# Expert rows by index instead of whole blocks, results of the tails by index, and no rows of zeros

## The chip, the cores and the metric

The kernel runs on the 8 cores of one Trainium2 chip. Each core takes a quarter of one of the two sequences: 2048 tokens of its own, and 130 more (the 16 meta tokens or the tokens ahead of its own) that the short convolution and the attention window need. The time is that of the slowest core in device microseconds, as the median of several runs.

## The reference

A trunk of two layers with 1024 features. Layer 0 is a gated short convolution and then a mixture of 32 experts; layer 1 is a sliding-window attention over shared keys and values and then a second mixture of 32 experts; a final normalization follows. What matters here is the mixture:

```python
# a group of 8 experts by argmax, then the best 2 of its 8 experts
combine = ...                       # (T, 32), two nonzero weights per token
for e in range(N_EXPERTS):
    hdn = jax.nn.silu(t @ w_gate[e]) * (t @ w_up[e])          # 1024 -> 256
    out = out + (hdn * combine[:, e:e + 1]) @ w_down[e]       # 256 -> 1024
```

The kernel computes only the two chosen experts of each token. With 2176 tokens in layer 0 and 2048 in layer 1, an expert gets 136 and 128 rows on average, but unevenly.

## The kernel before

**Stages.** The convolution with norm and router (`phase_conv`, 0 to about 395 us of core 7), a `barrier` in which the tables of overflow slots are made (`overflow_dve`, `overflow_pe`), the experts of layer 0 (`phase_moe(0)`, to about 787), keys, values, attention and the second router (`phase_stream`, to about 1205), a second barrier, the experts of layer 1 (`phase_moe(1)`, about 1245 to 1585) and the final stage (`phase_final`).

**Slots.** The router gives every (token, choice) a slot of a table `xs` in device memory, where POOL scatters the token's normalized bf16 row (line 160). Expert e has 128 main slots (rows 128 e on), 32 tail slots (rows 4096 + 32 e on), 160 in all (`CAP`); what exceeds these goes to overflow slots behind. Results lie in `ys` in the same slots, in f32, and are gathered back by slot. Since most experts don't fill their slots, one transfer of zeros fills the first 5120 rows of `xs` in the convolution (line 684, from `zrow`, whose clearing is line 845); the first scatter waits for it (semaphore "zero", line 531).

**Units of work.** `SEQS` sets a fixed order: m0 m1 o0 o1 m2 o2 m3 o3 and so on, 32 main units (one expert with its 128 + 32 slots) and 33 or 31 overflow units of 128 slots. An overflow unit's expert is known only at run time, so its rows (`xo`) and weights (`wo`, into `wov` or a fourth part of `arena`) are gathered by index tables `o_rx` and `o_rw`; indices out of bounds are skipped, and most overflow units are empty. Core 7 has one that is not, o0, in each layer; on core 6 all are empty.

**TensorE** (`moe_pe`) runs, for unit k: the first two products of unit k+1 (`GU_pe`, line 1066), the transposition of the rows of unit k+3 (`XT_pe`, line 1029), then the last product of unit k (`DN_pe`, line 1090). A main unit's last product is two parts: the 128 main rows, then the 32 tail rows (four matmuls of 512 columns, 32 rows of PSUM). ScalarE copies the tails' result to `yh` (line 1133), VectorE the main one to `ym`.

**Transfers.** SP's hardware queue (q1) loads the main rows of an expert (`xg`, line 950, three buffers), the tails of four experts at once (`xh`, line 948), stores `ym` and `yh`, and loads the weights of about half the experts, which POOL had copied as bf16 to `wb` in idle times (`load_copied`, line 627). POOL's software queue (q0) loads the other experts' weights with a cast from f32 to bf16 (`load_w`, line 621, part 0 the first two matrices, part 1 the last), gathers `xo` and `wo` (line 156), and scatters `yo`. Each queue's instructions are in program order on their engine, each behind its waits. At the start of an expert stage VectorE clears `wov` (line 1187), POOL clears five `xo`.

Of the kernel before, what the change touches and what calls it, by code (L numbers as in the profile page):

```python
# [6 lines left out]
F32 = mybir.dt.float32  # L7
# [16 lines left out]
NE = 32  # L24
# [18 lines left out]
for _k, _n in (("base", 32), ("rest", 32), ("delta", 32), ("turn", 32), ("w4", 4), ("w32", 32), ("thr", 1), ("i32", 32), ("one32", 32),  # L43
               ("p", 1)):
    CST[_k] = (NCST, _n)
    NCST += _n
# [38 lines left out]
SOFT = {"x", "win", "wout", "zero", "sc", "sd", "cp", "w", "xo", "wo", "yo", "wk", "wv", "ya", "yb", "cs", "tab", "wq", "woa", "fy", "wx"}  # L85
# [5 lines left out]
def build_program():  # L91
# [31 lines left out]
    with ExitStack() as es:  # L123
# [66 lines left out]
        o_rx = [sb(es, "o_rx%d" % i, [128, NOV[i]], I32) for i in range(2)]  # L190
        o_rw = [sb(es, "o_rw%d" % i, [128, NOV[i]], I32) for i in range(2)]
# [5 lines left out]
        def cc(k):  # L197
# [3 lines left out]
        c_base, c_rest, c_delta, c_turn, c_w4, c_w32, c_thr, c_i32, c_one32, c_p = [  # L201
            cc(k) for k in ("base", "rest", "delta", "turn", "w4", "w32", "thr", "i32", "one32", "p")]
# [296 lines left out]
        def dispatch_pool(l, d, i, B):  # L499
# [25 lines left out]
            for b in range(nb):  # L525
# [4 lines left out]
                if l == 0 and bb == 0:  # L530
                    pool.wait_ge(S("zero"), 16)
# [4 lines left out]
        def overflow_room(l, room):  # L536
# [4 lines left out]
            for k, n in (("onesf", 128), ("cum", 32), ("le", 32), ("lc", 32), ("ce", 32), ("ej", 1), ("cp", 1), ("bj", 1), ("cn", 1), ("hi", 1),  # L541
                         ("b128", 1), ("t1", 1), ("t2", 1), ("four", 4), ("diag", 4 * NOV[l]), ("iv", NOV[l]), ("at", NOV[l]), ("aw", NOV[l])):
# [12 lines left out]
        def overflow_dve(l, room):  # L555
# [12 lines left out]
            V(nc.vector.memset(O["onesf"], 1.0))  # L568
            dve.wait_ge(S("ovp"), 2 * l + 1)
# [34 lines left out]
            V(nc.vector.tensor_copy(out=o_rx[l][:], in_=O["iv"]))  # L604
            nc.vector.tensor_copy(out=o_rw[l][:], in_=O["aw"]).then_inc(S("table"), 1)
# [47 lines left out]
        def phase_conv():  # L653
            with ExitStack() as st:
                w_out = sb(st, "w_out", [128, NCH, D], BF16)
                cw = sb(st, "cw", [128, 8, 3], F32)
                zrow = sb(st, "zrow", [128, D], BF16)
# [16 lines left out]
                def conv_sp():  # L674
# [5 lines left out]
                    for i in range(2):  # L680
                        nc.sync.dma_start(out=es32[i], in_=sinkrow_d[i:i + 1, :]).then_inc(S("tab2"), 16)
                    sp.wait_ge(S("zrow"), 1)
                    sp.wait_ge(S("win7"), 16)
                    nc.sync.dma_start(out=xs[0:32 * CAP, :].rearrange("(a p) d -> p a d", p=128),
                                      in_=zrow[:].bitcast(U16).unsqueeze(1).to_broadcast([128, 32 * CAP // 128, D])).then_inc(S("zero"), 16)
# [157 lines left out]
                def conv_dve():  # L843
                    dve.wait_ge(S("cw"), 16)
                    nc.vector.memset(zrow[:], 0.0).then_inc(S("zrow"), 1)
# [61 lines left out]
        def phase_moe(l):  # L907
            with ExitStack() as st:
# [7 lines left out]
                xg = [sb(st, "xg%d" % i, [128, D], BF16) for i in range(3)]  # L916
# [6 lines left out]
                yh = [sb(st, "yh%d" % i, [T2, D], F32) for i in range(2)]  # L923
# [19 lines left out]
                def load_x(e):  # L943
                    g = gm(l, e)
                    if e % 4 == 0:
                        gh = e // 4 + 8 * l
                        sp.wait_ge(S("turn"), turn_id[("h", l, e // 4 - 2)] + 1 if e >= 8 else 0)
                        nc.sync.dma_start(out=xh[gh % 2][:].bitcast(U16), in_=xs[4096 + e * T2:4096 + e * T2 + 128, :]).then_inc(S("xh%d" % (gh % 2)), 16)
                    sp.wait_ge(S("turn"), turn_id[("m", l, e - 3)] + 1 if e >= 3 else 0)
                    nc.sync.dma_start(out=xg[g % 3][:].bitcast(U16), in_=xs[e * 128:(e + 1) * 128, :]).then_inc(S("xg%d" % (g % 3)), 16)  # L950

                def moe_sp():
                    for name, n in rows_landed(l):
                        sp.wait_ge(S(name), n)
                    for e in range(3):
                        load_x(e)
                    for k in range(K):
                        for kk in (0, 1, 2, 3) if k == 0 else (k + 3,):
                            if kk < K and seq[kk][0] == "m" and seq[kk][1] + 3 < NE:
                                load_x(seq[kk][1] + 3)  # L960
                        kind, i = seq[k]
                        if kind == "m":
# [9 lines left out]
                            sp.wait_ge(S("y67"), G0 + k + 1)  # L972
# [939 lines left out]
```

## Time and profile before

| What | Value |
|---|---|
| median of 3 runs | 1698.37 us (1697.28 to 1701.19) |
| profiled execution | 1685.41 us; the span of its slowest core, 7, is 1683.7 us |
| TensorE (PE) busy | 1246.9 us, 74% of the span |
| VectorE (DVE), ScalarE (ACT), GpSimd (POOL) | 820.9, 726.3 and 606.6 us |
| device memory read, written | 566.11 and 163.58 MB |
| chain that ended last | PE 40%, DMA 26%, DVE 16%, issue 10% |

The profile is of one execution. The span runs from the first to the last instruction of a core; the engines' busy times overlap. The chain goes back from the last instruction to whatever released each step, so its shares say what the end waited for, summed over stages that have different limits.

### The profile page before, as it was taken

What the parts mean: (1) busy time and instruction counts of PE and PEld (TensorE: products, weight loads), DVE (VectorE), ACT (ScalarE), POOL (GpSimd) and SP (SyncE); (2) the same over time, 40 slices, a digit from 0 to 9 for tenths busy, and PEclk for the clock granted to TensorE, in tenths of its full rate; (3) what the DMA queues carried; (4) which work ended last, traced back from release to release, by engine and by line L of the source; (5) the groups of instructions that cost most, each with busy time, mean ns of one, the idle gap of its engine ahead of it and who ended that gap; (6) DMA issues with size and microseconds to landing.
All of it is one profiled execution on the core that took longest, in us unless ns stands there. A gap on an engine that the chain in (4) does not pass through costs nothing.

```text
span 1683.7 us, 33942 instructions; the slowest of 8 cores (1639.9 to 1683.7 us)
## 1 busy us (share of the span) xinstructions
PE 1246.9 (74%) x11496; PEld 962.3 (57%) x11496; DVE 820.9 (49%) x1989; ACT 726.3 (43%) x1134; POOL 606.6 (36%) x819
## 2 busy tenths in 40 slices
PE   3899899982588687785378888887628788887453
PEld 2797688862466566564245566664526566665342
DVE  2466567754123222222468888887433232222278
ACT  2454344432233233333457767777213333333353
POOL 3010323334333234232255455452343333332372
PEclk9899899985799899898599999998659999989765
DMA  9999798794789999896999966656947999999695
GB/s 164 229 164 201 146 141 123 126 183 117 167 210 244 215 204 256 189 238 198 274 146 161 165 144 142 104 101 113 196 130 200 241 246 247 247 242 243 206 327 195
DMA packets 109260, 319.30 MB, mean 190 GB/s; under 512 B 36702, under 2 KB 47326, under 8 KB 98036
## 3 DMA queue, kind: packets, MB, share of 16 engines
q0 software_dynamic: 58224, 176.54, 60.9%
q1 hardware_dynamic: 50868, 140.59, 24.5%
q8 instruction: 96, 1.57, 0.4%
q14 instruction: 72, 0.59, 0.1%
HBM read 566.11 MB, written 163.58 MB: 433 GB/s over the span
## 4 chain that ended last, share of the span: by engine, by line
PE 40%; DMA 26%; DVE 16%; issue 10%; ACT 4%; POOL 2%; DVEq 1%; another core or an unknown queue 0%; ACTq 0%; SPq 0%; POOLq 0%
PE psb L1066 11%; DMA sb_wov<-wcat,sb_o_rw 9%; DMA sb_arena<-wcat,sb_o_rw 6%; PE psb L725 6%; PE psb L1090 6%; PE psb L399 3%; DMA ys<-sb_yh 3%; PE psb L1415 3%; PE psb L1029 2%; PE psb L737 2%; PE psb L1466 2%; DMA sb_arena<-w_in 2%; DVE sb_rp L1593 1%; DMA sb_QQ<-wq 1%; PE psb L310 1%
## 5 line engine op out<-in xcount | busy, mean ns | idle before, releaser
L1175 DVE TENSOR_TENSOR sb_hd<-psb,sb_sil 128x256 bf16<-128x256 f32 (+1 forms) x128 | 58.6, 458 | 468.0 <-PE psb L1066 424.7
L725 PE MATMUL psb<-sb_xnA,sb_arena 128*128 128x256 bf16 (+1 forms) x1728 | 206.4, 282 | 21.3 <-DVE sb_xnA L829 12.2
L725 PEld LDWEIGHTS psb<-sb_xnA,sb_arena 128*128 128x128 bf16 x1728 | 170.8, 104 | 46.3 <-issue 23.2
L1090 PE MATMUL psb<-sb_arena,sb_hd 128*128 128x512 bf16 (+1 forms) x644 | 168.6, 393 | 5.4 <-ACT sb_yh L1133 4.3
L1066 PEld LDWEIGHTS psb<-sb_xT,sb_arena 128*128 128x128 bf16 x2048 | 142.0, 98 | 26.9 <-issue 26.0
L1066 PE MATMUL psb<-sb_xT,sb_arena 128*128 128x160 bf16 x2048 | 154.2, 234 | 1.4 <-ACT sb_sil L1123 0.9
L1133 ACT ACTIVATE sb_yh<-psb 32x1024 f32<-32x1024 f32 x64 | 64.8, 1013 | 190.7 <-PE psb L1090 165.0
L156 POOL DMA_INDIRECT sb_xo<-xs,sb_o_rx x64 | 65.6, 1025 | 186.5 <-PE psb L1029 158.7
L1066 PE MATMUL psb<-sb_xU,sb_wov 128*128 128x128 bf16 x992 | 77.0, 249 | 63.7 <-DMA sb_wov<-wcat,sb_o_rw 63.5
L1114 ACT ACTIVATE sb_xT<-psb 128x1024 bf16<-128x1024 bf16 x64 | 65.4, 1024 | 133.1 <-PE psb L1029 126.9
L1066 PE MATMUL psb<-sb_xU,sb_arena 128*128 128x128 bf16 x1056 | 73.0, 234 | 63.2 <-DMA sb_arena<-wcat,sb_o_rw 56.8
L1123 ACT ACTIVATE sb_sil<-psb 128x256 f32<-128x256 f32 (+1 forms) x128 | 52.6, 411 | 153.1 <-PE psb L1066 148.8
L1066 PEld LDWEIGHTS psb<-sb_xU,sb_wov 128*128 128x128 bf16 x992 | 71.9, 114 | 76.9 <-issue 75.8
L1066 PEld LDWEIGHTS psb<-sb_xU,sb_arena 128*128 128x128 bf16 x1056 | 68.0, 106 | 77.2 <-issue 75.8
L1090 PEld LDWEIGHTS psb<-sb_arena,sb_hd 128*128 128x128 bf16 (+1 forms) x644 | 55.6, 100 | 76.9 <-issue 41.3
L160 POOL DMA_INDIRECT xs<-sb_xr,sb_slot x66 | 67.7, 1025 | 86.8 <-DVE sb_slot L495 47.8
L156 POOL DMA_INDIRECT sb_y<-ys,sb_slot x66 | 75.8, 1149 | 43.2 <-PE psb L1477 22.6
L1415 PE MATMUL psb<-sb_xb,sb_arena 128*128 128x256 bf16 (+1 forms) x656 | 80.9, 278 | 13.9 <-DVE sb_rp L1593 6.1
L1184 DVE COPY sb_ym<-psb 128x1024 f32<-128x1024 f32 x64 | 78.2, 1221 | 20.3 <-PE psb L1090 19.9
L614 POOL DMA_DIRECT2D wb<-wcat x99 | 52.3, 537 | 98.4 <-PE psb L725 98.0
L861 DVE TENSOR_TENSOR sb_u<-psb,sb_gcs 128x256 f32<-128x256 f32 (+1 forms) x72 | 29.4, 408 | 117.4 <-PE psb L725 81.8
L1415 PEld LDWEIGHTS psb<-sb_xb,sb_arena 128*128 128x128 bf16 x656 | 63.9, 100 | 35.2 <-issue 22.6
(216 smaller groups left out, 2670.5 us busy)
## 6 DMA issues: line engine op xcount, KB each, us to landing
wb<-wcat POOLq DMA_DIRECT2D x99, 512.0 KB, 14.0
sb_arena<-wb SPq DMA_DIRECT2D x33, 1024.0 KB
ys<-sb_ym SPq DMA_DIRECT2D x64, 512.0 KB
sb_arena<-wcat POOLq DMA_DIRECT2D x31, 1024.0 KB
sb_arena<-wb SPq DMA_DIRECT2D x33, 512.0 KB
sb_xg<-xs SPq DMA_DIRECT2D x64, 256.0 KB
sb_arena<-wcat POOLq DMA_DIRECT2D x31, 512.0 KB
xs<-sb_zrow SPq DMA_DIRECT2D x1, 10240.0 KB, 119.8
```

Source lines behind the costliest of these rows:

```text
L156: return nc.gpsimd.indirect_dma_start(out=out, out_offset=None, in_=src, in_offset=bass.IndirectOffsetOnAxis(ap=idx, axis=0), bounds_check ...
L160: return nc.gpsimd.indirect_dma_start(out=dst, out_offset=bass.IndirectOffsetOnAxis(ap=idx, axis=0), in_=src, in_offset=None, bounds_check ...
L614: nc.gpsimd.dma_start(out=dst, in_=src).then_inc(S("cp%d%d" % (l, i % 4)), 16)
L725: mm = nc.tensor.matmul(ph(bank, half, n), lhsT=wcol(j, c, part), rhs=xn[ti % 2][:, c, :n], start=(c == 0), stop=(c == NCH - 1))
L1066: mm = nc.tensor.matmul(ps[:, bank * 512 + f * n:bank * 512 + (f + 1) * n], lhsT=w_[:, col:col + 128], rhs=x_[:, c, 0:n], start=(c == 0), ...
L1090: mm = nc.tensor.matmul(ps[0:b - a, (bank + half) * 512:(bank + half + 1) * 512], lhsT=hd[G % 2][:, f, a:b], rhs=w_[:, col:col + 512], sta ...
L1114: nc.scalar.activation(out=xT[gm(l, i) % 5][:, :, 0:128], in_=ps[:, (n % 2) * 512:(n % 2) * 512 + 512].bitcast(BF16).rearrange("p (c x) -> ...
L1123: nc.scalar.activation(out=sil[G % 2][:, :, 0:n], in_=ps[:, 1024:1024 + 2 * n].rearrange("p (f x) -> p f x", f=2), func=AF.Silu).then_inc( ...
L1133: nc.scalar.activation(out=yh[g % 2][:], in_=ps[0:T2, 3072:4096], func=AF.Copy).then_inc(S("y67"), 1)
L1175: nc.vector.tensor_tensor(out=hd[G % 2][:, :, 0:n], in0=ps[:, 1536:1536 + 2 * n].rearrange("p (f x) -> p f x", f=2), in1=sil[G % 2][:, :, ...
L1184: nc.vector.tensor_copy(out=ym[g % 2][:], in_=ps[:, 2048:3072]).then_inc(S("ymc"), 1)
L1415: mm = nc.tensor.matmul(ph(4, half, n), lhsT=w3[:, c, col + half * 128:col + half * 128 + 128], rhs=x_[:, c, :n], start=(c == 0), stop=(c ...
```

## The change

Nothing writes zeros to `xs` any more. Main rows and tails are gathered by POOL through two new index tables, `r_main` (128 x 32) and `r_tail` (128 x 8), in which empty slots are out of bounds and so skipped; since a skipped row leaves its buffer as it was, VectorE clears the buffers once at the start of each expert stage. There are five main buffers in place of three, and a load is issued five experts ahead. The tables, and `r_out` for results, are made by eight more VectorE instructions in `overflow_dve` from the experts' counts.

The tails' last product computes each quarter of the 1024 output columns in a column group of its own, so that the result lies on 128 partitions x 256 columns; ScalarE copies that, and POOL scatters it to `ys` as pieces of 256 values by `r_out`, empty slots skipped. `yh` becomes four buffers of that shape. `o_rx` and `o_rw` are one pair for both layers.

```diff
 overflow_dve
+            V(nc.vector.tensor_scalar(out=O["em"], in0=cnt[l][:], scalar1=c_p, scalar2=float(1 << 20), op0=ALU.is_le, op1=ALU.mult))
+            V(nc.vector.tensor_scalar(out=O["et"], in0=cnt[l][:], scalar1=c_tp, scalar2=float(1 << 20), op0=ALU.is_le, op1=ALU.mult))
+            done()
+            for r in range(4):
+                q = slice(32 * r, 32 * r + 32)
+                V(nc.vector.scalar_tensor_tensor(out=r_tail[q, :], in0=O["et"][q, r:32:4], scalar=c_hp[q, :], in1=c_base[q, 0:8],
+                                                 op0=ALU.add, op1=ALU.add))
+            V(nc.vector.scalar_tensor_tensor(out=r_main[:], in0=O["em"], scalar=c_p, in1=c_base, op0=ALU.add, op1=ALU.add))
+            V(nc.vector.scalar_tensor_tensor(out=r_out[:], in0=O["et"], scalar=c_yp, in1=c_base, op0=ALU.add, op1=ALU.add))
...
 phase_conv
-                    nc.sync.dma_start(out=xs[0:32 * CAP, :].rearrange("(a p) d -> p a d", p=128),
-                                      in_=zrow[:].bitcast(U16).unsqueeze(1).to_broadcast([128, 32 * CAP // 128, D])).then_inc(S("zero"), 16)
...
 load_x (was called by moe_sp, now by moe_pool)
-                        nc.sync.dma_start(out=xh[gh % 2][:].bitcast(U16), in_=xs[4096 + e * T2:4096 + e * T2 + 128, :]).then_inc(S("xh%d" % (gh % 2)), 16)
-                    sp.wait_ge(S("turn"), turn_id[("m", l, e - 3)] + 1 if e >= 3 else 0)
-                    nc.sync.dma_start(out=xg[g % 3][:].bitcast(U16), in_=xs[e * 128:(e + 1) * 128, :]).then_inc(S("xg%d" % (g % 3)), 16)
+                        pool.wait_ge(S("turn"), turn_id[("h", l, e // 4 - 2)] + 1 if e >= 8 else 0)
+                        gather(xh[gh % 2][:].bitcast(U16), r_tail[:, e // 4:e // 4 + 1], xs[:], NSLOT - 1).then_inc(S("xh%d" % (gh % 2)), 16)
+                    pool.wait_ge(S("turn"), turn_id[("m", l, e - 5)] + 1 if e >= 5 else 0)
+                    gather(xg[g % 5][:].bitcast(U16), r_main[:, e:e + 1], xs[:], NSLOT - 1).then_inc(S("xg%d" % (g % 5)), 16)
+                def store_tail(i):
+                    g = gm(l, i)
+                    pool.wait_ge(S("y67"), unit_m[(l, i)] + 1)
+                    scatter(ys.rearrange("n (q d) -> (n q) d", q=4), r_out[:, i:i + 1], yh[g % 4][:].bitcast(I32),
+                            4 * NSLOT - 1).then_inc(S("yh%d" % (g % 4)), 16)
...
 moe_sp
-                            sp.wait_ge(S("y67"), G0 + k + 1)
-                            nc.sync.dma_start(out=ys[4096 + i * T2:4096 + (i + 1) * T2, :], in_=yh[g % 2][:].bitcast(I32)).then_inc(S("yh%d" % (g % 2)), 16)
...
 moe_pool
+                    pool.wait_ge(S("clearx"), 7 * l + 2)
+                    load_x(0)
+                    pool.wait_ge(S("clearx"), 7 * l + 6)
+                    for e in range(1, 4):
+                        load_x(e)
                     for i in range(5):
                         mm = nc.gpsimd.memset(xo[i][:].bitcast(F32), 0.0)
                     mm.then_inc(S("cleared"), 1)
+                    pool.wait_ge(S("clearx"), 7 * l + 7)
+                    load_x(4)
...
+                            if kk < K and seq[kk][0] == "m" and seq[kk][1] + 5 < NE:
+                                load_x(seq[kk][1] + 5)
                         kind, i = seq[k]
                         if kind == "m":
                             if i + 3 < NE and i + 3 not in COPIED[l]:
                                 pool.wait_ge(S("up"), G0 + k + 1)
                                 load_w(l, i + 3, 0)
+                            if k and seq[k - 1][0] == "m":
+                                store_tail(seq[k - 1][1])
...
                             if late:
                                 load_w(l, late, 1)
                                 late = 0
+                            if seq[k - 1][0] == "m":
+                                store_tail(seq[k - 1][1])
                             pool.wait_ge(S("y67"), G0 + k + 1)
...
 DN_pe
+                        for f in range(2):
+                            for q in range(4):
+                                col = 4096 + f * 1024 + q * 256
+                                mm = nc.tensor.matmul(ps[32 * q:32 * q + 32, 3072:3328], lhsT=hd[G % 2][:, f, 128:CAP],
+                                                      rhs=w_[:, col:col + 256], start=(f == 0), stop=(f == 1))
...
 DN_act
-                        nc.scalar.activation(out=yh[g % 2][:], in_=ps[0:T2, 3072:4096], func=AF.Copy).then_inc(S("y67"), 1)
+                        nc.scalar.activation(out=yh[g % 4][:], in_=ps[:, 3072:3328], func=AF.Copy).then_inc(S("y67"), 1)
...
 moe_dve
+                    for b in (xh[0], xg[(NE * l) % 5], xg[(NE * l + 1) % 5], xg[(NE * l + 2) % 5], xg[(NE * l + 3) % 5], xh[1], xg[(NE * l + 4) % 5]):
+                        nc.vector.memset(b[:].bitcast(F32), 0.0).then_inc(S("clearx"), 1)
                     nc.vector.memset(wov[:].bitcast(F32), 0.0).then_inc(S("table"), 1)
```

The main rows' last product keeps its form and its place ahead of the tails', and the order of units is unchanged.

## Rows read from the trace of the kernel before

**Rows 1.** Cores: span from first to last instruction, mean granted TensorE clock.

```profile
core 1: 1674.4 us, clock 0.860
...
core 6: 1680.0 us, clock 0.856
core 7: 1683.7 us, clock 0.863
```

**Rows 2.** Core 7 by stretches; columns as in the first line.

```profile
core 7: us, PE busy (x) PEld busy (x) DVE busy (x) ACT busy (x) POOL busy (x), PEclk, DMA share, GB/s
0.00:395.00 395.00, 326.43 (x2885) 285.47 (x2885) 230.93 (x725) 166.59 (x405) 102.17 (x186) 0.91 0.92 164
520.00:765.00 245.00, 186.38 (x2079) 142.08 (x2077) 63.62 (x109) 83.56 (x111) 83.21 (x92) 0.92 0.96 224
1300.00:1500.00 200.00, 166.46 (x1796) 125.87 (x1794) 56.43 (x96) 72.81 (x97) 71.54 (x78) 0.92 1.01 241
```

**Rows 3.** Chain of waits and timeline, layer 1: start us, us, what.

```profile
1400.05 0.60 POOL L621 DMA_DIRECT2D sb_arena<-wcat  x1
...
1405.13 10.53 DMA sb_wov<-wcat,sb_o_rw
...
1415.90 3.08 PE psb L1066 x32
1418.98 0.85 PE psb L1029 x8
...
1426.16 9.55 DMA sb_wov<-wcat,sb_o_rw
...
1487.47 11.64 DMA sb_wov<-wcat,sb_o_rw
```

**Rows 4.** The page's DMA queues and issues.

```profile
q0 software_dynamic: 58224, 176.54, 60.9%
q1 hardware_dynamic: 50868, 140.59, 24.5%
...
sb_xg<-xs SPq DMA_DIRECT2D x64, 256.0 KB
sb_xh<-xs SPq DMA_DIRECT2D x16, 256.0 KB
ys<-sb_yh SPq DMA_DIRECT2D x64, 128.0 KB
```

**Rows 5.** Stretches of core 7 with gathers or scatters; columns as in rows 2.

```profile
1588.00:1618.00 30.00, 13.10 (x57) 10.81 (x58) 14.52 (x17) 11.28 (x10) 21.86 (x20) 0.50 0.97 303
1232.00:1243.00 11.00, 0.94 (x3) 0.60 (x3) 5.90 (x28) 0.00 (x0) 7.25 (x8) 0.50 0.24 95
1574.00:1576.00 2.00, 2.00 (x21) 1.34 (x21) 1.22 (x1) 0.85 (x1) 0.00 (x0) 1.00 0.03 0
```

**Rows 6.** Waits of POOL: total us, times, longest.

```profile
POOL xs L160 <- DMA xs<-sb_zrow: 22.8, 1, 22.8
```

**Rows 7.** VectorE in the first barrier, core 7.

```profile
411.82 0.25 DVE L599 SCALAR_TENSOR_TENSOR sb_xnb<-sb_xnb,sb_cst_sb 128x33 f32<-128x33 f32 x1
```

**Rows 8.** Timeline of core 7, start of the first expert stage.

```profile
415.26 0.32 SPq L948 DMA_DIRECT2D sb_xh<-xs  x1
...
415.75 2.62 DVE L1187 MEMSET sb_wov<- 128x3072 f32 x1 [2.85 <-POOL sb_epsb L300]
...
424.60 1.00 POOL L156 DMA_INDIRECT sb_wov<-wcat,sb_o_rw  x1 [0.27 <-issue]
...
426.27 1.01 PE L1029 MATMUL psb<-sb_identb,sb_xh 128*128 128x128 bf16 x8 [15.11 <-DMA sb_xh<-xs]
...
437.47 1.77 POOL L621 DMA_DIRECT2D sb_arena<-wcat  x3
```

**Rows 9.** Timeline of core 6, starts of both expert stages.

```profile
412.78 0.32 SPq L948 DMA_DIRECT2D sb_xh<-xs  x1
...
415.54 1.01 PE L1029 MATMUL psb<-sb_identb,sb_xh 128*128 128x128 bf16 x8 [6.86 <-DMA sb_xh<-xs]
...
1258.06 0.99 POOL L156 DMA_INDIRECT sb_wov<-wcat,sb_o_rw  x1 [0.30 <-issue]
...
1264.70 0.64 POOL L621 DMA_DIRECT2D sb_arena<-wcat  x1
```

**Rows 10.** Line groups by shape, core 7: count, busy us, mean ns, idle before.

```profile
L1090 PE MATMUL psb<-sb_arena,sb_hd 128*32 128x512 bf16 x256 | 66.3, 381 | 0.3 <-ACT sb_yo L1137 0.3
L1133 ACT ACTIVATE sb_yh<-psb 32x1024 f32<-32x1024 f32 x64 | 64.8, 1013 | 190.7 <-PE psb L1090 165.0 <-issue 13.4 <-DMA ys<-sb_yh 12.3
```

**Rows 11.** TensorE's timeline in the attention of core 7.

```profile
902.49 0.39 PE L1441 MATMUL psb<-sb_QQ,sb_KA 32*128 32x512 bf16 x2
```

More of the change, by code:

```diff
@@ L189, in build_program @@
         flat = arena[:, :, :].rearrange("p a b -> p (a b)")
-        o_rx = [sb(es, "o_rx%d" % i, [128, NOV[i]], I32) for i in range(2)]
-        o_rw = [sb(es, "o_rw%d" % i, [128, NOV[i]], I32) for i in range(2)]
+        o_rx = [sb(es, "o_rx", [128, NOV[0]], I32)] * 2
+        o_rw = [sb(es, "o_rw", [128, NOV[0]], I32)] * 2
+        r_main = sb(es, "r_main", [128, 32], I32)
+        r_tail = sb(es, "r_tail", [128, 8], I32)
+        r_out = sb(es, "r_out", [128, 32], I32)
         kvalid = sb(es, "kvalid", [128, 3, NKB], F32)
@@ L199, in cc @@
             return cst[:, a:a + n]
-        c_base, c_rest, c_delta, c_turn, c_w4, c_w32, c_thr, c_i32, c_one32, c_p = [
-            cc(k) for k in ("base", "rest", "delta", "turn", "w4", "w32", "thr", "i32", "one32", "p")]
+        c_base, c_rest, c_delta, c_turn, c_w4, c_w32, c_thr, c_i32, c_one32, c_p, c_tp, c_hp, c_yp = [
+            cc(k) for k in ("base", "rest", "delta", "turn", "w4", "w32", "thr", "i32", "one32", "p", "tp", "hp", "yp")]
         xT3 = xT_d.rearrange("(c p) t -> p c t", p=128)
@@ L529, in dispatch_pool @@
                 pool.wait_ge(S("xr"), bb + 1)
-                if l == 0 and bb == 0:
-                    pool.wait_ge(S("zero"), 16)
                 for k in range(2):
@@ L603, in overflow_dve @@
             done()
-            V(nc.vector.tensor_copy(out=o_rx[l][:], in_=O["iv"]))
-            nc.vector.tensor_copy(out=o_rw[l][:], in_=O["aw"]).then_inc(S("table"), 1)
+            V(nc.vector.tensor_copy(out=o_rx[l][:, 0:J], in_=O["iv"]))
+            nc.vector.tensor_copy(out=o_rw[l][:, 0:J], in_=O["aw"]).then_inc(S("table"), 1)
         def copy_w(l, x):
@@ L915, in phase_moe @@
                 xo = [sb(st, "xo%d" % i, [128, D], BF16) for i in range(5)]
-                xg = [sb(st, "xg%d" % i, [128, D], BF16) for i in range(3)]
+                xg = [sb(st, "xg%d" % i, [128, D], BF16) for i in range(5)]
                 xh = [sb(st, "xh%d" % i, [128, D], BF16) for i in range(2)]
@@ L922, in phase_moe @@
                 ym = [sb(st, "ym%d" % i, [128, D], F32) for i in range(2)]
-                yh = [sb(st, "yh%d" % i, [T2, D], F32) for i in range(2)]
+                yh = [sb(st, "yh%d" % i, [128, D // 4], F32) for i in range(4)]
                 yo = [sb(st, "yo%d" % i, [128, D], F32) for i in range(2)]
@@ L1005, in moe_pool @@
                                 load_w(l, i + 3, 0)
+                            if k and seq[k - 1][0] == "m":
+                                store_tail(seq[k - 1][1])
+                            if i + 3 < NE and i + 3 not in COPIED[l]:
                                 if k + 1 < K and seq[k + 1][0] == "o" and seq[k + 1][1] + 2 < J:
@@ L1208, in ys_landed @@
             nm, no = NE * (l + 1), NOV[0] + (NOV[1] if l else 0)
-            return [("%s%d" % (w, p), 16 * ((n + 1 - p) // 2)) for w, n in (("ym", nm), ("yh", nm), ("yo", no)) for p in range(2)]
+            return [("%s%d" % (w, p), 16 * ((n + 1 - p) // 2)) for w, n in (("ym", nm), ("yo", no)) for p in range(2)] + [
+                ("yh%d" % p, 16 * (nm // 4)) for p in range(4)]
         def phase_stream():
@@ L1866, in prep_shared @@
     put("one32", 1.0)
-    put("p", np.arange(128, dtype=np.float32)[:, None])
+    p128 = np.arange(128, dtype=np.float32)[:, None]
+    put("p", p128)
+    put("tp", 128 + p128 % 32)
+    put("hp", 4096 + p128)
+    put("yp", 4 * (4096 + p128 % 32) + p128 // 32)
     S["triu"] = np.triu(np.ones((128, 128), np.float32), 1)
```

51 lines of the change are left out of this document (22 added, 29 removed).

## The prediction

> **What bounds the kernel now.** First the view of the cores: cores 7 and 6 end last, 1683.7 and 1680.0 us, core 1 follows nine behind [rows 1]. Whatever helps core 7 alone is worth 3.7 us, so both are costed. The sum is made against the profiled execution, 1685.41 us, which is core 7's span and 1.7 us around it. The median, 1698.37, is 1.0077 of that, and the result is carried over by this ratio. Runs spread from 1697.28 to 1701.19; 0.2% (3.4 us) is about what a measurement of this kernel can tell from no change.
>
> Then core 7 cut into stages [rows 2]. In 0 to 395 us (convolution) TensorE is busy 326 of 395. In the expert stages TensorE is busy 186 of 245 and 166 of 200, and the sixteen DMA engines 0.96 and 1.01 of the time, at 224 and 241 GB/s. The expert stages are bound by transfers, and there the change works.
>
> The chain of waits agrees [rows 3]: in each period of 20.6 us in layer 1 (two main experts, two overflow units; 1405.13 to 1487.47 is four) stands a gather of overflow weights of 10 to 12 us. This unit is empty: its gather moves nothing, yet lands 10.53 us after 1405.13. Ahead of it in POOL's software queue is half an expert's weights, issued at 1400.05. So two things must hold for a shorter period: less work for the DMA engines, and no more of it ahead of that gather.
>
> **What the change takes from the DMA engines.** In each layer the page's issues [rows 4] lose 32 + 8 loads of 256 KB and 32 stores of 128 KB: 10.49 + 4.19 = 14.68 MB. Priced by the hardware queue's line [rows 4] (24.5% of 1683.7 us for 140.59 MB = 2.93 us of all sixteen engines per MB), that is 43.0 us per layer.
>
> What comes instead are 2 KB rows. The reference's router fills on core 7 4021 main and 323 tail slots in layer 0, 3876 and 215 in layer 1: 8.90 MB of rows gathered and 1.32 MB of tail results scattered, then 8.38 and 0.88 MB. Prices come from stretches in which gathers or scatters are nearly alone [rows 5]. In 1588 to 1618 us: 0.97 x 30 us for 303 GB/s x 30 us = 9.09 MB, or 3.20 us per MB. In 1232 to 1243: 0.24 x 11 us for 1.05 MB, or 2.53. An empty scatter of 128 indices, alone in 1574 to 1576, costs 0.03 x 2 = 0.06 us. Gathers at 3.20, tails at 2.53 and some 2 us of empty slots make 33.5 and 31.0 us. Saved: 9.5 + 12.0 = 21.5 us of DMA time. Bounds: everything at 3.20 with the tails' 1 KB pieces dearer, 17; everything at 2.53, 33. As the stages are at 0.96 to 1.01, I take 0.8 of the saving as time, 17 us (end effects and the overflow gathers' latency keep the rest).
>
> **The zero write.** It is 10 MB in the convolution, some 31 us of DMA time at the same price. The waits view names it once: POOL waited 22.8 us before the first scatter [rows 6], and neither TensorE nor VectorE waits for it or for that POOL stretch; TensorE's own work hides it. Taken: 0 (0 to -3, if weights land earlier beside it).
>
> **The barriers.** VectorE gets eight small operations ahead of the overflow tables, of 0.15 to 0.25 us like its neighbours [rows 7], at a place where it is on the chain of waits: 8 x 0.17 = +1.4 us. The second barrier may hide them. I take +1.5 for both (0 to 3).
>
> **The start of each expert stage.** Now SP issues the first loads at 415.26, while POOL issues five gathers at 1.27 us apart and the first cast weights follow at 437.47 [rows 8]. Afterwards POOL also issues the tails' and main rows' gathers: eleven more before the first weights, and it waits for VectorE's clears (a 128x3072 clear takes 2.62 us [rows 8], so 0.4 each, 0.9 for the first two). On core 7: 424.60 + 1.0 + 1.5 + 11 x 1.27 = 441.1 against 437.47, +3.5 us, in either layer. The first rows also queue behind core 7's one live overflow weight gather; already from the other queue they took 11 us beside it, 415.26 to 426.27, and only 2.8 on core 6, where that gather is empty [rows 8, 9]. On core 6: 1258.06 + 1 + 1.5 + 12 x 1.3 = 1276 against 1264.70 in layer 1 [rows 9], +11; +5 in layer 0. Three experts' weights lie loaded by then, which cover part. I charge 5 us on core 7 and 10 on core 6 (0 to 8, 0 to 16). What waits behind POOL's waits for the clears is the overflow gathers and the weights, both counted here.
>
> SP is relieved: its copied weights no longer stand behind a wait for a tail result or a row buffer. I give this nothing by itself (their transfer finds the engines full).
>
> **The tails' last product.** Four matmuls of 512 columns take 0.38 us each [rows 10], though they yield 32 rows; in their place stand eight of 256 columns in four column groups, the 128x32 form already there, so the order of array shapes is as before. Each has half the columns, 0.19; one after another that is 1.5 us, unchanged. In pairs they take half: the nearest row of groups is two 32x128 tiles in attention, where a pair of 512 columns takes 0.39, no longer than one [rows 11]. ScalarE's copy of 32x1024 (1.01 us [rows 10]) becomes 128x256, some 0.4. During the transfer-bound cycle both lie under the wait for weights and are worth nothing; only some 14 units at the ends of the stages run back to back: 14 x 0.2 = -3 us (0 to -6; +3 if switching groups costs instead).
>
> The Trainium skill, TensorEngine Tiling (Array Packing), section Key Properties, states that different tiles can load weights and multiply in parallel; by it all four groups could run at once, a quarter of the time, and the end of the range (-6) would apply. The pair in rows 11 agrees as far as two tiles.
>
> Tail scatters add 32 POOL instructions of 1.0 us per layer, and 40 gathers: 72 us per layer on an engine busy 83 of 245 us [rows 2]. It has room: 83 + 72 x 245/330 = 136 of 245. What a tail scatter waits for (the copy of the unit before) is done before POOL gets there in the steady cycle. New is also POOL's wait, in an overflow unit, for the transposition three units ahead, before the main gather into its buffer. Behind it stand the next gather of overflow weights, a second half of cast weights and the overflow scatter. The gather already waits for this unit's last product, which TensorE issues after that transposition, so POOL is held no longer: 0. Without that cover it is the transposition, 0.85 us in rows 3, in each of 32 periods, 27 us, on the side of the slower rival.
>
> **Sum.** Core 7: 1685.4 - 17 + 1.5 + 5 - 3 = 1672. Core 6: 1681.7 - 17 + 1.5 + 10 - 3 = 1673. The slower one is -12 on the profile; times 1.0077, the median is 1698.4 - 11.5 = 1687.
>
> **Rivals.**
> *The software queue becomes the path.* Per period, a main gather of 0.27 MB now stands between the half weights and the empty overflow gather. By the price of rows 5 it adds 0.84 us; at the pace of the 1 MB of weights ahead of it, which land in 10.5 us [rows 3] and are read as twice as much f32, 1.3. The relief of the hardware queue returns 0.7 per period (21.5 us over 32 periods). Net 0.14 to 0.6 over 32 periods, 5 to 19 us, plus the starts and barriers (1.5 + 10) less 3 and none of the saving: +13 to +27, about 1715. It decides from 0.7 us of added queue time per period. For it: the chain of rows 3 is that queue's latency, not its bytes. Against it: with engines at 1.01 any byte less shortens that latency too.
> The Trainium skill, DMA: Bandwidth & Descriptors, section Queues, rings and completion order, says that a DMA engine goes round-robin between the queues it has work for. By it, what moves from the hardware queue into the software queue takes its share of turns along and lengthens the latter, which would make the slower case; that core 7's 11 us load on the hardware queue was slowed by the gather on the other, to four times core 6's, bears it out only for a start, not for the cycle.
> *No change.* Gathered rows cost half the saving again (2 KB pieces beside casting weights), and the starts take the rest: -8.5 + 1.5 + 10 - 3 = 0, 1698.
> *A larger gain.* All the bound of 33 us is saved, the starts are covered by the weights already loaded, and the groups give 6: -33 + 1.5 + 3 - 6 = -34, 1664.
>
> **Chances.** Forecast 0.42 (own range 1677 to 1695), larger gain 0.18, no change 0.17, slower 0.23. Faster than 1695: 0.60; within: 0.17; slower than 1702: 0.23. The range for eight in ten runs from 1664 (half of the larger-gain case below it) to 1712 (half of the slower case above it).
>
> **What would show it.** HBM bytes written fall by over 10 MB and the hardware queue's packets by some 20,000; q0's bytes rise by 20 MB. DMA share in the two expert windows stays near 1 while the period falls from 20.6 to about 20.0 us: saving right. If the period stays or grows while the DMA share falls below 0.9, the software queue is the path and the forecast is wrong. First cast weights of a layer 3 to 11 us later: start right; if TensorE then waits for weights of the fourth expert, the charge is too small. Eight tail matmuls within 0.9 us or less: groups work. Wrong would make it above all a price of row gathers beyond 4.5 us per MB, which eats the saving (9 MB x 1.3 = 12 us per layer).

## The result and the profile after

The changed kernel takes 1757.49 us (median of 4 runs, 1743.91 to 1764.06) against 1697.82 before: the ratio is 1.0333, with a 95% interval of 1.0295 to 1.0371. It is slower by 3.3%, where 1687 us was forecast, and lies outside the range of 1664 to 1712. The profiled execution took 1756.28 us.

The view of the cores first, as in rows 1:

```profile
core 0: 1754.3 us, clock 0.807
core 1: 1742.9 us, clock 0.804
...
core 6: 1726.2 us, clock 0.840
core 7: 1735.0 us, clock 0.836
```

In this one execution cores 0 and 1 went through the convolution at a lower granted clock than before (0.79 against 0.93 between 100 and 380 us, TensorE busy 276 of 280), and cores 2 and 3 through 1300 to 1500 us at 0.75, while cores 0 to 3 of the other three runs have 0.83 to 0.84 over their whole span; so the comparison below is made on core 7, and by means over the eight cores. Core 7 is 51 us longer than in rows 1.

The second view is core 7 by stretches, the columns of rows 2 (span, busy time of TensorE, its weight loads, VectorE, ScalarE and POOL, granted clock, DMA share, GB/s). The last line is a stretch of 4 us inside one period, which is read further down.

```profile
520.00:765.00 245.00, 179.61 (x2046) 141.19 (x2044) 60.36 (x105) 64.55 (x104) 126.86 (x135) 0.86 0.85 200
1300.00:1500.00 200.00, 149.70 (x1732) 117.90 (x1733) 53.89 (x89) 53.83 (x88) 106.03 (x112) 0.86 0.81 205
1429.00:1433.00 4.00, 4.00 (x57) 3.13 (x55) 2.25 (x3) 0.82 (x2) 1.66 (x2) 1.00 0.47 102
```

Against [rows 2] the DMA engines fall from 0.96 and 1.01 to 0.85 and 0.81, and TensorE does less in the same time. Fewer bytes did not end in less time; they ended in idle transfer engines. Here is the same stretch of a period before, on core 7, after the overflow weights' gather of [rows 3] has landed at 1415.66:

```profile
1418.00:1424.00 6.00, 6.00 (x60) 4.60 (x58) 2.34 (x3) 1.45 (x2) 1.63 (x2) 0.84 1.02 362
```

There the hardware queue (rows, results, copied weights) moved 2.12 of the 2.17 MB and filled the engines at 362 GB/s while TensorE worked; in the changed kernel 1429 to 1433, as long after its own gather (1425.49), stands at 0.47 and 102 GB/s. It is so in the mean too: from 4 to 8 us after that gather has landed, the share is 0.99 to 1.00 over nine periods before and 0.36 to 0.49 over ten periods after.

The page's queues (of core 0, the slowest now; [rows 4] are core 7's) show that the change moved what it said:

```profile
q0 software_dynamic: 67696, 196.23, 60.0%
q1 hardware_dynamic: 31140, 100.74, 16.5%
```

The hardware queue lost 19,728 packets and 39.9 MB, the software queue gained 19.7 MB (19.5 on core 7), and 10.49 MB less were written to device memory (163.58 to 153.09). On core 7 the packets' time grew by 35 us of all sixteen engines in the software queue (60.9% of 1683.7 us to 61.1% of 1735.0) and fell by 128 in the hardware queue (24.5 to 16.4%).

The chain of waits in layer 1 of core 7 is the view of rows 3, and shows where the time goes:

```profile
1391.86 11.10 DMA sb_wov<-wcat,sb_o_rw
...
1412.82 0.16 POOL sb_xg L156
...
1414.09 11.40 DMA sb_wov<-wcat,sb_o_rw
1425.49 0.24 issue
1425.73 3.41 PE psb L1083 x32
...
1435.65 11.63 DMA sb_wov<-wcat,sb_o_rw
1447.28 0.35 issue
1447.63 3.57 PE psb L1083 x32
...
1502.79 11.24 DMA sb_wov<-wcat,sb_o_rw
```

From 1391.86 to 1502.79 are five periods: 22.2 us each, where [rows 3] has 20.6. Over more of the chain the difference on this core is smaller: 21.6 us over ten periods from 1349.23, against 20.7 over nine from 1300.79 before. The same empty gather of overflow weights is on the chain, and takes a little longer. Split by what the chain consists of, a period is:

| Core 7, layer 1, us per period | gather | TensorE | issue, POOL, ScalarE | sum |
|---|---|---|---|---|
| before, nine periods | 10.2 | 9.5 | 1.1 | 20.7 |
| changed, ten periods | 10.9 | 8.2 | 2.5 | 21.6 |

TensorE's part is shorter, as the tails' product is (below); the gather's 0.7 and 1.4 us of other pieces are more than that. POOL's own order shows where these come from, in its timeline (start us, us, line, idle time before and what ended it), first before and then in the changed kernel:

```profile
1421.64 0.60 POOL L621 DMA_DIRECT2D sb_arena<-wcat  x1
1426.16 1.03 POOL L156 DMA_INDIRECT sb_wov<-wcat,sb_o_rw  x1 [3.92 <-PE psb L1090]
```


```profile
1431.42 0.61 POOL L631 DMA_DIRECT2D sb_arena<-wcat  x1
...
1434.33 1.05 POOL L156 DMA_INDIRECT sb_xg<-xs,sb_r_main  x1 [2.29 <-PE psb L1046]
1435.65 1.00 POOL L156 DMA_INDIRECT sb_wov<-wcat,sb_o_rw  x1 [0.27 <-ACT sb_yo L1161]
```

The main rows' gather stands between the cast weights (1431.42) and the overflow weights' gather, 1.3 us of POOL; before, POOL stood idle for 3.92 us ahead of that gather and issued it once the product was done. The 32 products behind the gather take 3.2 us on average (1.95 to 3.57) in the changed kernel and 2.95 (2.34 to 3.56) before, at a mean granted clock of 0.86 against 0.92.

To compare kernels I use the length of an expert stage: from the first product on a main unit's rows to the last output product, both from TensorE's records, as a mean over the eight cores of one profiled execution. The changed kernel with and without the zeros, which should agree here, differ by 4 us in the sum of both stages, and the two profiles of one kernel (e2_x_sp and e16_x_sp_again, 654.2) by 3, so less than about 5 us says nothing. The last column compares each kernel with runs of before beside it.

| Kernel | layer 0 | layer 1 | sum, us | time against before (95%) |
|---|---|---|---|---|
| before | 349.2 | 318.0 | 667.2 | 1 |
| changed | 374.0 | 341.8 | 715.8 | 1.0333 (1.0295 to 1.0371) |
| e1_order | 370.5 | 335.0 | 705.5 | 1.032 from two runs, no interval |
| e2_x_sp | 343.0 | 314.3 | 657.3 | as e16_x_sp_again 0.9977 (0.9944 to 1.0009) |
| e3_tail_sp | 365.6 | 334.2 | 699.8 | 1.0210 (1.0175 to 1.0244) |
| e4_plain_pool | 366.5 | 333.9 | 700.4 | 1.0218 (1.0189 to 1.0246) |
| e5_both_sp | 339.1 | 321.2 | 660.3 | 0.9971 (0.9925 to 1.0018) |
| e6_zero | 371.7 | 340.3 | 712.0 | 1.0275 (1.0202 to 1.0348) |
| e7_empty_x | 358.2 | 326.6 | 684.8 | 1.012 from two runs, no interval |
| e8_cols | 342.1 | 319.0 | 661.1 | 0.9966 (0.9931 to 1.0000) |
| e10_wo_first | 362.8 | 326.7 | 689.5 | 1.0127 (1.0049 to 1.0205) |
| e11_before_wo_first | 361.2 | 328.1 | 689.3 | 1.0115 (1.0079 to 1.0150) |
| e12_x_sp_wo_first | 353.6 | 317.9 | 671.5 | 0.9991 (0.9949 to 1.0034) |
| e13_order_wo_first | 361.3 | 330.2 | 691.5 | 1.0118 (1.0023 to 1.0214) |
| e14_empty128 | 351.2 | 326.0 | 677.2 | 1.0067 (1.0031 to 1.0103) |
| e15_empty16 | 352.2 | 321.0 | 673.2 | 1.0073 (1.0039 to 1.0108) |

The expert stages of the changed kernel are 48.6 us longer than before (49.8 on cores 4 to 7 alone), four fifths of the 59.7 us between the medians. The rest lies outside of them and was not followed: TensorE's first product on a main unit's rows comes 4.2 us later on core 7 in layer 0 (433.6 against 429.4), and the time from one stage to the other is 7 us longer, mean over the cores.

### The profile page after: what moved, and what is told of

Its sections match the earlier page's. It is cut to its first block, busy times and chain, and to the rows that moved or that the text cites. A ratio compares the mean times of both kernels' runs of the same rounds, so it can differ in the third digit from the quotient of the medians.

```text
span 1754.3 us, 34381 instructions; the slowest of 8 cores (1709.0 to 1754.3 us)
## 1 busy us (share of the span) xinstructions
PE 1267.5 (72%) x11653; PEld 1004.2 (57%) x11752; DVE 829.8 (47%) x2018; ACT 688.3 (39%) x1134; POOL 758.3 (43%) x963
## 3 DMA queue, kind: packets, MB, share of 16 engines
HBM read 566.11 MB, written 153.09 MB: 410 GB/s over the span
## 4 chain that ended last, share of the span: by engine, by line
PE 44%; DMA 28%; DVE 12%; issue 9%; POOL 4%; ACT 3%; DVEq 1%; POOLq 0%; ACTq 0%; SPq 0%
DMA sb_wov<-wcat,sb_o_rw 14%; PE psb L730 11%; PE psb L1083 11%; DMA sb_arena<-wcat,sb_o_rw 5%; PE psb L402 4%; PE psb L742 4%; DMA sb_y<-ys,sb_slot 3%; PE psb L1106 3%; PE psb L1442 3%; PE psb L1046 2%; DMA sb_arena<-w_in 2%; PE psb L313 2%; DVE sb_rp L1620 1%; DMA sb_QQ<-wq 1%; PE psb L1493 1%
## 5 line engine op out<-in xcount | busy, mean ns | idle before, releaser
L730 PE MATMUL psb<-sb_xnA,sb_arena 128*128 128x256 bf16 (+1 forms) x1728 | 231.8, 304 | 22.9 <-DVE sb_xnA L834 11.7
L730 PEld LDWEIGHTS psb<-sb_xnA,sb_arena 128*128 128x128 bf16 x1728 | 183.2, 112 | 60.2 <-issue 24.5
L1083 PE MATMUL psb<-sb_xU,sb_wov 128*128 128x128 bf16 x992 | 90.8, 275 | 125.5 <-DMA sb_wov<-wcat,sb_o_rw 125.5
L1083 PEld LDWEIGHTS psb<-sb_xU,sb_wov 128*128 128x128 bf16 x992 | 85.1, 127 | 138.0 <-issue 136.8
L1083 PE MATMUL psb<-sb_xU,sb_arena 128*128 128x128 bf16 x1056 | 76.9, 241 | 57.3 <-DMA sb_arena<-wcat,sb_o_rw 57.3
L1138 ACT ACTIVATE sb_xT<-psb 128x1024 bf16<-128x1024 bf16 x64 | 65.5, 1024 | 131.5 <-PE psb L1046 131.5
L1083 PEld LDWEIGHTS psb<-sb_xU,sb_arena 128*128 128x128 bf16 x1056 | 73.0, 110 | 67.2 <-issue 62.5
L1106 PE MATMUL psb<-sb_arena,sb_hd 128*128 128x512 bf16 x347 | 98.2, 403 | 3.0 <-issue 0.4
L156 POOL DMA_INDIRECT sb_xg<-xs,sb_r_main x64 | 65.2, 1019 | 73.4 <-PE psb L1046 52.0
L1157 ACT ACTIVATE sb_yh<-psb 128x256 f32<-128x256 f32 x64 | 24.6, 384 | 156.2 <-PE psb L1114 145.5
```

The lines of the kernel that those rows point to most:

```text
L156: return nc.gpsimd.indirect_dma_start(out=out, out_offset=None, in_=src, in_offset=bass.IndirectOffsetOnAxis(ap=idx, axis=0), bounds_check ...
L730: mm = nc.tensor.matmul(ph(bank, half, n), lhsT=wcol(j, c, part), rhs=xn[ti % 2][:, c, :n], start=(c == 0), stop=(c == NCH - 1))
L1083: mm = nc.tensor.matmul(ps[:, bank * 512 + f * n:bank * 512 + (f + 1) * n], lhsT=w_[:, col:col + 128], rhs=x_[:, c, 0:n], start=(c == 0), ...
L1106: mm = nc.tensor.matmul(ps[:, (bank + half) * 512:(bank + half + 1) * 512], lhsT=hd[G % 2][:, f, 0:128], rhs=w_[:, col:col + 512], start=( ...
L1138: nc.scalar.activation(out=xT[gm(l, i) % 5][:, :, 0:128], in_=ps[:, (n % 2) * 512:(n % 2) * 512 + 512].bitcast(BF16).rearrange("p (c x) -> ...
```

## The experiments

**Which part of the change costs: four kernels.**

e1_order moves one call from the top of an overflow unit to behind the gather of overflow weights:

```diff
                             if i + 2 < J:
                                 load_wo(i + 2)
+                            if k + 3 < K and seq[k + 3][0] == "m" and seq[k + 3][1] + 5 < NE:
+                                load_x(seq[k + 3][1] + 5)
```

> The changed kernel, but in every overflow unit POOL issues the gather of the next overflow weights ahead of the gather of main rows and tails. Theory A (the main rows' gather stands ahead of the overflow weights' gather, on POOL for some 1.3 us and then in the software queue): the wait of 11.1 to 12.1 us for those weights falls to about 10, the period of layer 1 from 22.2 us to 20.7 or below, and the time from about 1754 to 1700 to 1715. Theory B (2 KB rows by index cost the DMA engines too much wherever they stand in the queue): no change beyond 5 us, about 1750. Theory C (the tail scatters on POOL delay what follows them): no change, about 1754.

The mean over the cores falls by 10 us of the 49, and the time hardly (1.032). But the cores part. In layer 1, cores 4 to 7 go back to 323.8 us (345.5 changed, 319.9 before), with periods of 20.4 to 21.0 us and 1.1 us of issue in each, as theory A expected; cores 0 to 3 stay at 346.2 (338.2 changed, 316.0 before). The spans of the run of 1739 us part in the same way: 1668 to 1690 us on cores 4 to 7, 1690 to 1738 on cores 0 to 3. So the gather's place is most of the loss of layer 1 on four cores, while something that was not found replaces it on the other four.

e2_x_sp puts the rows back on SP:

```diff
-                    gather(xg[g % 5][:].bitcast(U16), r_main[:, e:e + 1], xs[:], NSLOT - 1)...
+                    nc.sync.dma_start(out=xg[g % 5][:].bitcast(U16), in_=xs[e * 128:(e + 1) * 128, :])...
```

(and so for `xh`, with the calls in `moe_sp` and the zeros as before).

> The changed kernel, but main rows and tails are loaded as whole blocks by SP again (five buffers, five experts ahead), with the rows of zeros written again in the convolution and no clearing of the buffers; the tails' column groups and their scatter by POOL stay. Theory A and theory B both expect the loss to go: 1690 to 1705, period of layer 1 about 20.5 us. Theory C expects it to stay: about 1750.

The loss is gone: the stages are 58 us shorter than in the changed kernel and 10 shorter than before. In fourteen further runs (e16_x_sp_again) its time cannot be told from before's.

> The kernel of e2_x_sp once more, for a verdict: rows as blocks by SP, tails by groups and scattered by POOL, zeros written. Its expert stages were 10 us shorter than before, mean over the cores; expected against before: 0.990 to 1.000.

e3_tail_sp stores the tails' results by SP:

```diff
-                    scatter(ys.rearrange("n (q d) -> (n q) d", q=4), r_out[:, i:i + 1], yh[g % 4][:].bitcast(I32),
-                            4 * NSLOT - 1)...
+                    nc.sync.dma_start(out=ys[4096 + i * T2:4096 + (i + 1) * T2, :].rearrange("r (q d) -> q r d", q=4),
+                                      in_=yh[g % 4][:].bitcast(I32))...
```

> The changed kernel, but the tails' results are stored as a block of 32 rows by SP (4 KB rows in four 1 KB pieces) and not scattered by POOL. Theory A and theory B: within 8 us of the changed kernel, 1745 to 1760. Theory C: most of the loss goes, 1700 to 1720.

16 us come back, neither what A and B nor what C expected. e4_plain_pool has the same two lines as e2_x_sp, but with `nc.gpsimd` in place of `nc.sync`, at the places of the gathers:

> The changed kernel, but POOL loads main rows and tails as whole blocks, not by index, at the same places of its program and in the same software queue; the rows of zeros are written again so that the empty slots have a value. Theory A: as slow as the changed kernel or slower by the empty slots' bytes, 1745 to 1775. Theory B (the index is what costs): faster, 1700 to 1725.

15 us come back, though more bytes move. Its 1722 us lie in the range that theory B expected, but by the ratios (1.0218 and 1.0333) two thirds of the loss stay. Whole blocks cost POOL 0.57 us to issue where a gather takes 1.02, as the tiles' views of the two kernels show:

```profile
L962 POOL DMA_DIRECT2D sb_xg<-xs x64: 538/572/628, 418.9 to 1559.2; - x64
```

```profile
L156 POOL DMA_INDIRECT sb_xg<-xs,sb_r_main x64: 997/1017/1072, 446.9 to 1593.6; - x64
```

The index is a part, by its longer issue or otherwise; most of the loss stays with any load in that queue.

**Is it bytes?** In e7_empty_x every main row's index is out of bounds (`is_le` against the slot becomes a comparison that always holds), so that the experts work without their main rows and the results are not the reference's.

> The changed kernel with all main rows' indices out of bounds: the 32 gathers of a layer are issued as before, with 128 elements each, but move no bytes (the main experts then work on zeros, so that the output is not the reference's, and the second router sees other values; layer 0 is the one to read). Theory D (each element of a software gather waits for a turn beside the hardware queue, whether or not it moves bytes, and POOL's time to issue it): layer 0's expert stage stays at 365 to 376 us, mean over the cores, against 374 in the changed kernel and 349 before. Theory E (the rows' bytes at the pace of the software queue, 0.11 MB per us, 0.25 MB for each main expert): the stage falls to 345 to 352 us.

Layer 0 falls to 358.2 us, between the two theories. Against e2_x_sp (343.0), where neither main rows nor tails use the software queue, the changed kernel loses 31 us in layer 0; 16 of these go with the bytes, 15 stay with the empty gathers. Here the DMA engines are at 0.86 in both stages of core 7, so they were not what was short. Layer 1 has other routes in this kernel and is not read.

**Are both moves independent?** e5_both_sp puts rows and tails on SP.

> The changed kernel with both kinds of transfer back on SP as whole blocks: main rows and tails loaded, tails' results stored in 1 KB pieces, rows of zeros written again. What is left of the change is five buffers instead of three and the tails' column groups. If what moved into the software queue is the whole loss, both expert stages together are at or below 657 us, mean over the cores (667 before, 716 changed), and the time is 1675 to 1690. If the column groups or the earlier loads cost something, 667 to 680 us and 1695 to 1710.

Its stages, 660.3 us, are within the noise of the 657 that were expected if what moved into the software queue is the whole loss. With e2_x_sp and e3_tail_sp it makes a square of four kernels (sums of both stages, us):

| | tails' results by SP | tails' results by POOL |
|---|---|---|
| rows by SP | 660.3 | 657.3 |
| rows by POOL | 699.8 | 715.8 |

Tail scatters alone cost nothing (-3, in the noise), rows alone 39.5, both 55.5. What is free while the rows are elsewhere costs 16 us once they are in the software queue. The times agree: 1.0333 with both moved and 1.0210 with the rows alone, intervals apart, and 0.9977 and 0.9971 without the rows. That the two share something that is used up, POOL's time or its queue, is the likely reading; no run tells which of the two. With both on SP the other queue begins to be waited for: layer 1 of e5_both_sp has waits like these in its chain, for results to be stored and for copied weights that SP's queue brings:

```profile
1388.37 17.85 DMA ys<-sb_ym
1421.30 17.70 DMA sb_arena<-wb
```

**The parts that were thought to be small.** e6_zero restores the zero write alone.

> The changed kernel with the rows of zeros written again in the convolution, and nothing else. The prediction put their removal at 0 to -3 us: the same time as the changed kernel within 4 us, convolution ending within 2 us of before. A rival is that the zeros' 10 MB cost the convolution's weights some of their time: 5 to 15 us slower than the changed kernel.

The intervals of its ratio and the changed kernel's overlap: the zeros are worth nothing that these runs show. e8_cols is the kernel before with the column groups only.

> The kernel before with one part of the change: the tails' last product in four column groups and ScalarE's copy of 128x256, stored by SP in 1 KB pieces. The prediction's -3 us for the groups: 1680 to 1695, expert stages together 660 to 667 us. The rival, that the eight matmuls or the small pieces cost time: 670 us or more, 1700.

6 us of the stages, and a ratio of 0.9966 that just reaches 1: about what was expected.

**Does the empty gather set the period?** e10_wo_first delays part 0 of the cast weights:

```diff
+                                defer = k + 1 < K and seq[k + 1][0] == "o" and seq[k + 1][1] + 2 < J
-                                pool.wait_ge(S("up"), G0 + k + 1)
-                                load_w(l, i + 3, 0)
+                                if not defer:
+                                    pool.wait_ge(S("up"), G0 + k + 1)
+                                    load_w(l, i + 3, 0)
...
                             if late:
+                                pool.wait_ge(S("up"), unit_m[(l, late - 3)] + 1)
+                                load_w(l, late, 0)
                                 load_w(l, late, 1)
```

> The changed kernel, but POOL issues both parts of the cast weights behind the gather of the next overflow weights, not part 0 ahead of it. Theory F (the period is the chain of an empty overflow gather behind cast weights and rows in the software queue, and the DMA engines have room: 0.85 busy): the wait for that gather falls from 11 to 12 us to 3 to 6, the period from 22.2 to 19.5 us or less, both expert stages together from 716 to 630 to 670 us, the time to 1640 to 1710. Theory G (the transfers' sum sets the period, the empty gather only stands where one looks): no change beyond 10 us, since the same bytes move.

26 of the 49 us come back with the same bytes, less than theory F's 46 to 86, and the DMA share of core 7 between 1350 and 1550 us rises from 0.88 to 0.97: theory G, no change beyond 10 us, is out. But the wait went on to the other empty gather, whose buffer is in `arena` and which now stands behind both parts of the weights, as the chain shows:

```profile
1376.63 13.66 DMA sb_arena<-wcat,sb_o_rw
1399.69 9.01 DMA sb_arena<-wcat,sb_o_rw
1419.14 10.83 DMA sb_arena<-wcat,sb_o_rw
```

The same edit in three other kernels:

> The kernel before with the same reordering alone. With the DMA engines at 0.96 to 1.01 there, theory F and theory G both expect little: within 15 us of before, 1675 to 1695; if TensorE then waits for cast weights that land 5 us later, up to 1705. A gain of 25 us or more would say that even there the chain, not the bytes, set the period.

> The kernel with rows loaded as blocks by SP (tails' groups and scatter as in the change, zeros written) and the same reordering. It moves some 3 MB less per layer than before and more than the changed kernel. Theory F: like the reordered kernel before, less the stores: 1660 to 1690. Theory G: 1685 to 1700, as without the reordering.

> The changed kernel with the overflow weights' gather ahead of both the cast weights and the next main rows. Theory F: the best of the four, since it moves the fewest bytes and nothing stands ahead of the empty gather: both expert stages together 620 to 655 us, 1630 to 1690. Theory G: 700 us and more, 1730 to 1755.

In the kernel before it costs 22 us of the stages and 1.15% of the time, with rows by SP 14 us: more than the 15 us that was allowed for, so the order before was the better one for its own queues. e13_order_wo_first, expected to be the best of the four, is no better than e10_wo_first. With this order, before and changed have the same stages (689.3 and 689.5). The moved rows are not free there: against e12_x_sp_wo_first (671.5), which differs from e10_wo_first in the rows and the zeros, they cost 18 us. With the order before they cost 58. So what the rows cost depends on where the empty gather stands in POOL's list, with the same bytes.

**What an empty gather costs.** The kernel before with 54 added gathers that move nothing; `empty()` gathers into a buffer that nobody reads, by 128 or by 16 indices that are all out of bounds:

```diff
+                            if kk < K and seq[kk][0] == "m" and seq[kk][1] + 5 < NE:
+                                pool.wait_ge(S("turn"), turn_id[("m", l, seq[kk][1])] + 1)
+                                empty()
```

> The kernel before, with one more gather of 128 indices, all out of bounds, issued by POOL for each main expert from the sixth on (27 in a layer), where the changed kernel issues the gather of main rows; it moves nothing and nobody needs it. Theory D (an element without bytes costs a place in the software queue, and POOL's time to issue): 0.3 to 0.6 us each, both expert stages together 15 to 30 us longer than before (682 to 697, mean over the cores). Theory E (only bytes cost): 667 as before, within 5.

> The same with 16 indices in place of 128 in each of the added gathers. If what the empty gather costs is POOL's time of 1 to 1.3 us for the instruction, as long as with 128. If it is the elements' places in the queue, an eighth of it: within 5 us of before, 667 to 672.

Both cost 0.7% (12 us, 0.22 us for each added gather), whether they have 128 elements or 16. So the instruction on POOL (1.02 and 0.91 us) and its place cost time without any bytes, against theory E. A cost of the elements, theory D's other part, is not seen, though the two intervals together would leave room for some 8 us of it.

## Why the prediction was wrong

**The step that failed** is "As the stages are at 0.96 to 1.01, I take 0.8 of the saving as time, 17 us". The saving of bytes was there, on the page, nearly to the packet. Nor was the gathers' price what the text had named as the likeliest error, one beyond 4.5 us per MB: the software queue's 19.5 MB more on core 7 came with 35 us more of packets' time, 1.8 us per MB, and the sum of both queues fell by 93 us, where the prediction's terms make 53 (21.5, and 31 for the zeros). But the share near 1 was not what set the time: in the kernel before, with the same bytes, another order on POOL costs 1.15% (e11_before_wo_first) and gathers that move nothing 0.7% (e14_empty128). The period is the chain of [rows 3]: product, issue by POOL, and landing behind what stands ahead in the software queue. What left the hardware queue had filled the engines while that chain waited elsewhere (whether it was wholly free no run shows by itself), and what entered POOL's list and its queue lay on the path. The prediction read the chain's length as following the bytes ("any byte less shortens that latency too"); on core 7 the gather went from 10.2 to 10.9 us and what lies between gathers, TensorE apart, from 1.1 to 2.5.

**The rival that came true** is the software queue as the path, with 0.23, and by the sign that the text had named (a longer period with a DMA share below 0.9). Its price was too small: 0.14 to 0.6 us net per period were worked out, and the stages' 48.6 us are 1.5 for each of the 32 periods. It gave the relief of the hardware queue back at 0.7 us, which no run shows, and counted one gather's bytes but not POOL's 1.3 us for it. Of the 31 us that the moved rows cost in layer 0, 16 go with the main rows' bytes (e7_empty_x); of their 58 us in both layers 15 go with a gather in place of a block (e4_plain_pool, which moves more bytes); and the tail scatters, priced at nothing, cost 16 beside them. These overlap and do not add up. How the rest divides between POOL's time and the queue was not separated, and why cores 0 to 3 gain nothing from e1_order stays open. The granted clock (0.92 in both expert stretches of [rows 2] against 0.86) is not enough to explain it: in e5_both_sp core 7 has 0.82 from 1350 to 1550 us, and its stage of layer 1 is shorter than before (314 against 323).

Here the Trainium skill, DMA: Bandwidth & Descriptors, section Queues, rings and completion order, which the prediction weighed, says that a DMA engine goes round-robin between queues that have work. The trace agrees in its counts: in each microsecond from 1420 to 1423 of core 7 before, empty elements of the software queue and packets of some 4 KB of the hardware queue started one for one (63 and 63, 94 and 94, 109 and 110). The counts show the two queues taking turns; that these turns are what costs is not shown, as e14_empty128 and e15_empty16 cost the same within their intervals.

**Point by point.** *Zero write*, 0: e6_zero shows no cost or gain, but its interval leaves room for some 12 us either way. *Barrier*, +1.5 us: the new operations run from 409.54 to 411.32 on core 7, 1.8 us; right. *Start*, first cast weights 3.5 us later on core 7: they are issued at 452.42 against 437.47 [rows 8], 15 us later; too small, since POOL's list there has waits for transpositions between the gathers, which were themselves late. TensorE's own delay there, 4.2 us to its first product, is near the 5 that were charged. On core 6, layer 1, it is 1292.64 against 1264.70 [rows 9] in a run whose first gather of that stage comes 14 us later (1260.50 against 1246.34): 14 of its own, where 11 were expected. *Tails' product*, -3 (0 to -6): eight matmuls keep TensorE busy for 0.42 us, four took 1.04 (66.3 us for 64 units in [rows 10], which the prediction read as four times 0.38):

```profile
L1114 PE MATMUL psb<-sb_arena,sb_hd 128*32 128x256 bf16 x512 | 26.8, 278 | 2.8 <-issue 2.5 <-ACT sb_yo L1161 0.3
L1157 ACT ACTIVATE sb_yh<-psb 128x256 f32<-128x256 f32 x64 | 24.6, 384 | 209.7 <-remote 103.5 <-PE psb L1114 70.8 <-issue 35.4
```

One takes 0.278 us and eight 0.42, so they overlap by far more than the four of before (0.381 and 1.04). The Trainium skill, TensorEngine Tiling (Array Packing), section Key Properties, has tiles running in parallel; the trace agrees, with 0.4 of the time where a quarter was the most that the prediction took from it. The end of the range, -6, is what e8_cols shows in the stages, just beyond their noise of 5. That the product is worth nothing in the cycle does not hold: TensorE's part of a period on the chain fell from 9.5 to 8.2 us. *Tail scatters*, nothing: right alone (e2_x_sp against e5_both_sp), wrong beside the rows, 16 us. *Wait for the transposition ahead of the main gather*, 0: what stands on the chain is not that wait alone but the gather's 1.3 us behind it, which delays the next issue; this cost was set at nothing. *Sum*: its own terms give -12.3 and 1686, not 1687.

## What to carry to other kernels

A DMA share near 1 did not mean here that bytes set the time: ask which queue's last transfer is waited for, and whether the rest is filler that may be late. Before moving a transfer to save bytes, look at which queue it leaves and which it enters, and count the instruction's place in the issuing engine's list as well as its bytes. A move that is free alone (the tail scatters) can cost beside another that goes the same way, so try two moves in a square of four. And look at the cores one by one: a mean over them hid that one reordering brought layer 1 almost back on half of them.

## What the runs showed that was not expected

Gathers that move nothing cost 0.7% of the time, with 16 indices (1.0073) as with 128 (1.0067), though empty elements appear as packets. Moving one call (e1_order) helped layer 1 on cores 4 to 7 and not on cores 0 to 3, with the same program on each. No version beats the kernel before beyond its interval; nearest are the column groups alone (0.9966, 0.9931 to 1.0000) and both kinds of transfer on SP (0.9971, 0.9925 to 1.0018).
